# Storing the bf16 copies of FFN weights and KV caches in internal DRAM for the later segment passes of a decoder trunk

### What does this kernel compute?

```python
def decoder_layer(x, conv4_buf, lru_h0, conv31_buf, mem_k, mem_v, p):
    x = x + FFN_RES * rmsnorm(swiglu(rmsnorm(x, p['g_ff1_pre']), p['ff1_w_gate'], p['ff1_w_up'], p['ff1_w_down']), p['g_ff1_post'])
    mix, new_conv4, new_h, new_conv31 = token_mixer(rmsnorm(x, p['g_mix_pre']), conv4_buf, lru_h0, conv31_buf, p)
    x = x + rmsnorm(mix, p['g_mix_post'])
    x = x + rmsnorm(memory_attention(rmsnorm(x, p['g_mem_pre']), mem_k, mem_v, p['w_q'], p['w_o']), p['g_mem_post'])
    x = x + FFN_RES * rmsnorm(swiglu(rmsnorm(x, p['g_ff2_pre']), p['ff2_w_gate'], p['ff2_w_up'], p['ff2_w_down']), p['g_ff2_post'])
    return x, new_conv4, new_h, new_conv31

def swiglu(x, w_gate, w_up, w_down):
    return (jax.nn.silu(x @ w_gate) * (x @ w_up)) @ w_down
```

### Which lines change?

Internal bf16 tensors in DRAM are added for the FFN weights and for the sample requests' keys and values. In segment 0 each FFN slab, once loaded with its cast, is also stored from the ring to its scratch tensor on SyncE's queue; the slot then has the store as a further reader. In segments 1 to 3 the FFN slabs are loaded from scratch, bf16 to bf16, on GpSimd's queue. In the mixer of segment 2, GpSimd's queue gets 32 casts from DRAM to DRAM (keys and values of two requests for each of 8 channel blocks), and the sample attention in segment 3 loads its slabs from there.

```diff
+    def dscr(name, shape):
+        return nc.dram_tensor(name, list(shape), BF16, kind="Internal").ap()
+
+    wgu_s = [dscr("wgu1_s", [NFC, 128, 2048]), dscr("wgu2_s", [NFC, 128, 2048])]
+    wd_s = [dscr("wd1_s", [8, 128, NFC * 128]), dscr("wd2_s", [8, 128, NFC * 128])]
+    kTs_s = dscr("kTs_s", [NREQ, 128, 2048])
+    vs_s = dscr("vs_s", [NREQ, 128, 2048])
...
-        def load_slab(src2d, width):
+        def load_slab(src2d, width, scr=None, skey=None):
             assert width <= 2048
             i = state["ring"] % NRING
             state["ring"] += 1
-            S.dma("pool", ring[i][:, :width], src2d, key=("ring", i), writes=[("ring", i)])
+            if scr is None:
+                S.dma("pool", ring[i][:, :width], src2d, key=("ring", i), writes=[("ring", i)])
+            elif state["si"] == 0:
+                S.dma("pool", ring[i][:, :width], src2d, key=("ring", i), writes=[("ring", i)])
+                S.dma("sp", scr, ring[i][:, :width], key=("scrst", i), reads=[("ring", i)], writes=[("scr", skey)])
+            else:
+                extra = ["kvcast_all"] if skey[0] in ("k", "v") else []
+                S.dma("pool", ring[i][:, :width], scr, key=("ring", i), reads=[("scr", skey)] + extra, writes=[("ring", i)])
             return ring[i], ("ring", i)
...
-                slab, rk = load_slab(wgu_d[li][j], 2048)
+                slab, rk = load_slab(wgu_d[li][j], 2048, scr=wgu_s[li][j], skey=("wgu", li, j))
...
-                    slab, rk = load_slab(wd_d[li][d][:, half * 1408:(half + 1) * 1408], 1408)
+                    slab, rk = load_slab(wd_d[li][d][:, half * 1408:(half + 1) * 1408], 1408,
+                                         scr=wd_s[li][d][:, half * 1408:(half + 1) * 1408], skey=("wd", li, d, half))
...
+                    if state["si"] == 2:
+                        for r in (2 * c, 2 * c + 1):
+                            S.dma("pool", kTs_s[r], kTs_d[r], key="kvcast", writes=[("scr", ("k", r))])
+                            S.dma("pool", vs_s[r], vs_d[r], key="kvcast", writes=[("scr", ("v", r))] + (["kvcast_all"] if r == NREQ - 1 else []))
...
-                        kslab, kk = load_slab(kTs_d[r], 2048)
+                        kslab, kk = load_slab(kTs_d[r], 2048, scr=kTs_s[r], skey=("k", r))
...
-                        vslab, vk = load_slab(vs_d[r], 2048)
+                        vslab, vk = load_slab(vs_d[r], 2048, scr=vs_s[r], skey=("v", r))
...
         for si in range(4):
+            state["si"] = si
```

More of the change, by code:

```diff
@@ L255, in build_program @@
         ps = [nc.alloc_psum_tensor("ps%d" % i, [128, 512], F32) for i in range(8)]
-        state = {"bank": 0, "pool": list(range(8)), "ring": 0, "held": set()}
+        state = {"bank": 0, "pool": list(range(8)), "ring": 0, "held": set(), "si": 0}
         def newbank():
```

### What did one profiled run look like?

How to read it: one execution, slowest core, us unless ns; L and a number is a source line. 1 busy time by engine, 2 the same in 40 slices (tenths; PEclk the granted TensorE clock), 3 DMA queues, 4 the chain that set the end, 5 groups by cost and what they waited for, 6 DMA issues and landing times.

```text
span 2649.1 us, 31238 instructions; the slowest of 8 cores (2624.0 to 2649.1 us)
## 1 busy us (share of the span) xinstructions
PE 2048.0 (77%) x10440; PEld 930.9 (35%) x10624; DVE 947.9 (36%) x1657; ACT 875.3 (33%) x1493; POOL 282.1 (11%) x538
## 2 busy tenths in 40 slices
PE   3966986698897986797969966986987875734896
PEld 1422432243332432242423422332543442323353
DVE  1123555321315653313125653213225554401423
ACT  1112573312114653212125643212214665311211
POOL 0111001111110010111110011110110000011010
PEclk9986997899898997897989988897998997766798
DMA  6957424677773343685863245674761211399364
GB/s 117 143 100 141 88 38 64 115 132 130 139 124 66 61 62 59 120 134 121 146 108 64 45 64 115 112 120 104 117 115 33 48 32 27 52 148 171 66 106 107
DMA packets 90185, 255.35 MB, mean 96 GB/s; under 512 B 9264, under 2 KB 12208, under 8 KB 89648
## 3 DMA queue, kind: packets, MB, share of 16 engines
q0 software_dynamic: 76896, 228.03, 52.6%
q1 hardware_dynamic: 13136, 25.32, 2.9%
HBM read 467.94 MB, written 13.38 MB: 182 GB/s over the span
## 4 chain that ended last, share of the span: by engine, by line
PE 55%; DVE 14%; ACT 13%; DMA 12%; issue 6%; DVEq 0%; ACTq 0%; SPq 0%; POOLq 0%; another core or an unknown queue 0%; POOL 0%
PE ps L299 51%; DMA ring<-wd 4%; DVE x_p L356 3%; DVE yg_p L350 3%; DMA ring<-kTs 2%; DVE hT_p L329 2%; PE ps L308 2%; ACT L280 2%; ACT L550 2%; PE ps L291 1%; DMA ring<-wo 1%; DMA ident<-ident 1%; ACT TX_p L550 1%; DVE d L616 1%; ACT TX_p L552 1%
## 5 line engine op out<-in xcount | busy, mean ns | idle before, releaser
L299 PE MATMUL ps<-hT_p,ring 128*128 128x512 bf16 (+1 forms) x3979 | 909.0, 387 | 43.2 <-DVE hT_p L329 26.5
L299 PEld LDWEIGHTS ps<-hT_p,ring 128*128 128x128 bf16 x4064 | 402.6, 100 | 521.5 <-issue 81.6
L299 PE MATMUL ps<-big_p,ring 128*128 128x512 bf16 x2124 | 500.7, 391 | 106.7 <-DMA ring<-wd 32.6
L299 PEld LDWEIGHTS ps<-big_p,ring 128*128 128x128 bf16 x2176 | 212.5, 100 | 382.3 <-issue 158.7
L384 DVE TENSOR_TENSOR big_p<-tg_p,ps 128x512 bf16<-128x512 f32 x176 | 121.0, 688 | 519.2 <-PE ps L299 507.1
L382 ACT ACTIVATE tg_p<-ps 128x512 f32<-128x512 f32 x176 | 105.1, 597 | 442.1 <-PE ps L299 442.0
L299 PE MATMUL ps<-Gb,d 128*128 128x512 bf16 x977 | 221.2, 381 | 18.8 <-DVE Gb L483 18.0
L340 ACT ACTIVATE sq_p<-ps 128x512 bf16<-128x512 f32 x128 | 76.4, 597 | 456.6 <-PE ps L299 456.6
L323 PE MATMUL ps<-sq_p,ones 128*128 128x512 bf16 (+1 forms) x131 | 74.3, 567 | 175.1 <-ACT sq_p L320 127.6
L107 POOL DMA_DIRECT2D ring<-wgu x176 | 92.9, 529 | 740.3 <-PE ps L299 709.2
L342 DVE TENSOR_SCALAR yg_p<-ps,vh 128x512 f32<-128x512 f32 x64 | 48.1, 751 | 325.5 <-ACT sq_p L340 325.5
(11 more groups left out here) (193 smaller groups left out, 1787.3 us busy)
## 6 DMA issues: line engine op xcount, KB each, us to landing
ring<-wgu POOLq DMA_DIRECT2D x176, 512.0 KB, 6.0
ring<-wd POOLq DMA_DIRECT2D x128, 352.0 KB, 5.8
ring<-win POOLq DMA_DIRECT2D x64, 512.0 KB, 5.9
ring<-wout POOLq DMA_DIRECT2D x48, 256.0 KB, 5.2
TX_p<-x_in SPq DMA_DIRECT2D x4, 2048.0 KB, 13.8
ring<-wq POOLq DMA_DIRECT2D x32, 256.0 KB, 4.6
ring<-wo POOLq DMA_DIRECT2D x32, 256.0 KB, 5.3
y_out<-x_p SPq DMA_DIRECT2D x4, 2048.0 KB, 8.0
```

What stands on the lines that cost most here:

```text
L299: ins = pe.matmul(o, l, r, start=(first and k == 0), stop=(last and k == n - 1))
```

### How fast was the old version?

| | us |
|---|---|
| median of the runs | 2651.39 (2650.71 to 2652.08) |
| the profiled execution's own time | 2650.62 |
| its span on the slowest core (core 2) | 2649.1 |
| spans of the 8 cores | 2624.0 to 2649.1 |
| PE busy | 2048.0 (77%) |
| DVE busy | 947.9 (36%) |
| ACT busy | 875.3 (33%) |
| POOL busy | 282.1 (11%) |

### Faster or slower?

New time over old: 1.0138, so slower.

The changed kernel took 2688.21 us (median; before, in the same session, 2650.45 us): 1.0138 times the kernel before, 95% interval 1.0122 to 1.0154. It is 1.4% slower, where 1% faster was forecast. Medians are over all runs; ratios compare only those in which neither half of the chip ran at a lower clock than the other.

A forecast was written before the change was run, and what follows sets the result against it. The prediction took TensorE to bound the kernel where the change acts, except in the sample attention, and summed 2651 - 65 + 37 to about 2623 us, between 2588 and 2668, with 0.74 for a result within 2%.

The forecast's parts named there:

- gains of 65 us: Sample attention about 43 us saved plus about 20 us of later down-projection waits; together about 65 us.
- 32 us for the stores of segment 0: Both FFNs of segment 0: storing each slab besides loading it adds 16 us each, latencies included.
- 5 us for the casts of segment 2: Mixer of segment 2: 32 casts, about 99 us of DMA beside 72 in 160 us; late win loads cost about 5 us.
- The sample attention saves 43 us: Sample attention: two slabs per request take 3.2 us instead of 5.9; sixteen requests save about 43 of 63.9 us waiting.
- The later down projections save 20 us: Later segments: about three quarters of the 32.6 us waits for wd fall there and mostly vanish, about 20 us.
- The gate/up copies: Gate/up weights: no gain listed; in segment 0 load plus store takes 4.7 us of DMA against 3.47 us of matmuls.
- Five slabs are loaded ahead: Each segment 0 FFN: five slabs loaded beforehand, the rest about 17 x 4.7 + 16 x 3.2 = 131 us, against about 122 now.
- the term for latencies: Each segment 0 FFN: an allowance of 7 us for latencies, making the loss 16 us.
- A cast from DRAM to DRAM costs what a casting load costs: Mixer of segment 2: casts priced by float32 bytes, about 3.1 us per 512 KB slab, about 99 us for 32.
- The strongest way to the other side: Segment 0 stores and segment 2 casts both cost more, ending near 2716 us; slower by over 2% had chance 0.10.
- no credit from the ring: Segment 0 FFNs: the stores get no credit from the full ring, costing 2 x 40 us.
- casts half as long again: Mixer of segment 2: DRAM to DRAM casts take half as long again as loads, stalling the mixer for 50 us.

### Why was the prediction wrong?

The prediction counted gains of 65 us, 32 us for the stores of segment 0 and 5 us for the casts of segment 2, and came to 1% faster. The kernel became 1.4% slower. By stages, as a mean over the cores, the gains were 56.8 us, the FFNs of segment 0 lost 53.6 us, the mixer of segment 2 lost 35.7 us, and 4 us lie elsewhere: +36.6 us. Of the 65 us between the forecast 2623 and the measured 2688 us, the mixer thus makes 31, the FFNs 22, the gains 8 and the rest 4.

**The main cause.** The stores of segment 0, the first of the four passes, cost 53.6 us, more than twice the 22.6 us that they win later. There each weight slab is loaded with its cast and stored as well, at a time when the loads alone kept the DMA engines 0.93 busy behind a TensorE that was busy 67.6 of 68 us. The loads and the stores together filled the engines (share 1.03), and gate/up went from 165.5 to 199.3 us, the down projections from 88.1 to 107.9 us. With the FFN half of the change alone the kernel took 2684.24 us, 1.013 times the kernel before (1.0106 to 1.0155). With the key/value half alone it took 2652.54 us, no difference (1.001, 0.9997 to 1.0022). With the whole change but no scratch for gate/up, 2649.56 us (0.9986, 0.9965 to 1.0006).

It is the bytes and not the wait for a slot of the ring, the five buffers that the slabs are loaded into. With stores of the same size from a constant tile, for which no slot waits, gate/up of segment 0 still took 199.3 us and its down projections 108.9 us. The stores are issued by SyncE and the loads by GpSimd, but a gate/up load landed after 12.1 us instead of 6.0. The Trainium skill says in "DMA: Bandwidth & Descriptors", under "Issuing engines are not separate DMA queues", that transfers of all issuing engines run on the same 16 DMA engines; the trace agrees, with the 12.1 us.

**Point by point.**

- *The sample attention saves 43 us by halving each slab's bytes.* Right in mechanism, somewhat large: 87.2 to 53.0 us, 34.2 us saved. The landing rate rose from 178 to 292 GB/s, and the DMA share was 0.88: the loads were not quite back to back.
- *The later down projections save 20 us.* Right: 22.6 us. On the slowest core 30.9 us of waits for these weights lie in segment 0, and only 3.6 us in the later segments.
- *The gate/up copies.* The forecast gave them no gain, and they have none: 540.1 us before and 540.5 after in segments 1 to 3, since their casting loads were already hidden behind 3.5 us of matmuls per slab. Their stores cost 33.8 us all the same. That alone should have warned that nearly two thirds of the store's bill buys nothing.
- *Five slabs are loaded ahead, so an FFN of segment 0 needs 17 x 4.7 us for gate/up and 16 x 3.2 us for the down projection, 131 us, and 7 us for latencies: 16 us more than now.* This step failed, by the term for latencies. The credit of five slabs was there on every core, and the price was nearly right (a load by the forecast's own rate of 164 MB per ms is 3.2 us and not 3.1, so 4.8 us with its store): from the first refill to the last landing the 17 slabs took 82.6 us, 4.9 us each, for the 80 us forecast. But the transfers do not fill the stretch from end to end. Before them lie 9.4 us until the first slot is free, behind them 7.6 us, in which the last slab is worked and the first of the down projection awaited: 17 us per FFN where 7 were allowed, and gate/up took 99.7 us. The down projection took 54 us for the 51 forecast. The present time, put at 122 us per FFN, was 126.8 us, which by luck hid 5 us of the error: 153.6 us after, 26.8 us more instead of 16.
- *A cast from DRAM to DRAM costs what a casting load costs, 3.1 us, so the mixer loses about 5 us.* This step failed, and is the largest error: 35.7 us. While casts alone ran, 105 GB/s landed, 5.0 us for 512 KB. The mixer works in eight channel blocks, each with two loads and now four casts: about 26 us of transfers against 16.6 us of work (measured: 25.6 us from block to block). With the same 32 casts at the same places but into SBUF, 171 GB/s landed, 3.1 us each, and the mixer stayed at 126.4 us: the forecast's price holds for that destination and not for DRAM. (These casts were also issued less densely, each waiting for an earlier one to land.) The forecast called the stretch nearly full, though its own terms, 99 and 72 us of DMA, exceed the 160 us; the run with the casts into SBUF shows that this was not the fault, for there the engines were full and TensorE waited for no transfer. Two casts per block instead of four, over two segments, left both mixers at 126.4 us and brought the kernel to 2647.33 us (0.9998 times before, 0.9983 to 1.0012).
- *The strongest way to the other side* was no credit from the ring, 2 x 40 us, and casts half as long again, a stall of 50 us, at 2716 us. Its second half came about (5.0 us against 3.1, 35.7 us lost); of the first only the size came near, 53.6 us, and not by its reason, since the credit was there.

The cast's price failed because the forecast counted the bytes that it reads and left out those that it writes to DRAM. Counting both, an estimate from the rates above: casting loads into SBUF 2 x 171 to 2 x 178 = 342 to 356 GB/s of DRAM traffic; casts from DRAM to DRAM 3 x 105 = 315; loads with stores, 220 GB/s moved and half of it stores, 3 x 110 = 330. One rate, 315 to 356 GB/s, covers all three. The Trainium skill gives in "DMA: Bandwidth & Descriptors", under "Specifications", an HBM limit of about 358 GB/s for one core; the rates here stay under it. No run separates a limit of DRAM from one of the DMA engines: that stays open.

### What carries over to other kernels?

A load that is hidden behind compute gains nothing from a smaller copy, and making the copy is paid at once, in the stretch where the engines have the least room; read the DMA share of that stretch before adding to it, not the mean of the span. As an estimate, price a transfer by all the DRAM bytes it reads and writes, and set the sum against the work per tile. Then add what lies outside the transfers, the time until the first slot is free and the work behind the last landing (17 us per FFN here); a ring that is full at the start saves only the loads that it holds. Work that must be added goes where the share is low: the same casts at half the density cost nothing. Both repairs at once, no gate/up scratch and the casts spread, were not run; an estimate from the runs, 2649.56 us less the 32.0 us that the mixer still lost there, is about 2618 us.

### What was not expected of the hardware?

A casting copy from DRAM to DRAM landed 105 GB/s as bf16, the same copy into SBUF 171 GB/s. And a DMA share of 1.04 with TensorE waiting for none of the transfers (casts into SBUF, 1400 to 1500 us) shows that a full share is no stall by itself. There six transfers took about 18.4 us against 16.6 us of work per block, and the slabs loaded ahead covered the lag over eight blocks; with 25.6 us per block, the casts into DRAM, TensorE first waited for weights in the fourth block (1.6 us, core 3).
